# A root per row block on ScalarE, and an earlier split of the first quarter of the turned heads

### What is the reference?

```python
def rmsnorm(x, g):
    xf = x.astype(jnp.float32)
    y = xf * lax.rsqrt(jnp.mean(xf * xf, axis=-1, keepdims=True) + EPS)
    return (y * g.astype(jnp.float32)).astype(x.dtype)
...
def diff_attention(xn, w_in, w_out, lq1, lk1, lq2, lk2, subln_g, layer_idx):
    ...
    o = rmsnorm(o, subln_g) * (1.0 - lam_init)
    return o.reshape(B, S, H * dv) @ w_out
...
def reference(...):
    for i in range(DEPTH):
        ...
        h = rmsnorm(x, norm_mix[i]) * (1.0 + sc_a) + sh_a
        ...                      # y: diff_attention in layer 0, retention in layer 1
        x = x + g_a * y
        h = rmsnorm(x, norm_ffn[i]) * (1.0 + sc_f) + sh_f
        x = x + g_f * moe(h, ...)
    return rmsnorm(x, final_norm)
```

### Which lines change?

ScalarE takes the root of each row block on its own, right behind that block's squares, with the division by D as its scale and EPS as its bias from a new tile `eps`; the operation on VectorE that made the mean is gone. VectorE takes the reciprocal of one block, scales that block, then does the other; in the final norm too, where the wait for the gain moves ahead of the roots. In the first layer ScalarE evicts and rounds quarters 0 and 1 of the turned heads ahead of the high part of the second output weight tile, and quarter 2 behind it; VectorE takes the low part of quarter 0 ahead of the copy of the last head.

```diff
--- before.py
+++ after.py
@@ -128,6 +128,7 @@
         ret_s = sb("ret_s", [P, T + P])
         ss = sb("ss", [P, 16])
         rs = sb("rs", [P, 16])
+        eps = sb("eps", [P, 1])
 
         banks = [ctx.enter_context(nc.psum_tensor(f"bank{i}", [P, 512], F32)) for i in range(8)]
         mod_dram = nc.dram_tensor("mod_dram", [DEPTH, 6, D], F32, kind="Internal").ap()
@@ -243,8 +244,8 @@
             sem(n) for n in ("w_hi", "w_lo", "rw_rounded", "rw_split", "oT_full", "oT_hi", "oT_split"))
         rows0_turned, rows_stored = sem("rows0_turned"), sem("rows_stored")
         gates_in, gate1_in, last_gain = sem("gates_in"), sem("gate1_in"), sem("last_gain")
-        sumsq, meansq, root, h_ready, h_turned, hT_act, hT_dve, hT_rounded, hT_split = (
-            sem(n) for n in ("sumsq", "meansq", "root", "h_ready", "h_turned", "hT_act", "hT_dve", "hT_rounded", "hT_split"))
+        eps_set, sumsq, root, h_ready, h_turned, hT_act, hT_dve, hT_rounded, hT_split = (
+            sem(n) for n in ("eps_set", "sumsq", "root", "h_ready", "h_turned", "hT_act", "hT_dve", "hT_rounded", "hT_split"))
         proj_done, proj_out = sem("proj_done"), sem("proj_out")
         scored, s_ready, exp_done, a_ready, a_turned, aT_ready, pv_done, o_ready = (
             sem(n) for n in ("scored", "s_ready", "exp_done", "a_ready", "a_turned", "aT_ready", "pv_done", "o_ready"))
@@ -594,8 +595,10 @@
                         act.wait_ge(x_new, TC * (n - 1) + tc + 1)
                     nc.scalar.activation(h[:, tc, :], X[:, tc, :], ACT.Square, accum_out=ss[:, tc:tc + 1]
                                          ).then_inc(sumsq, 1)
-                act.wait_ge(meansq, n + 1)
-                nc.scalar.activation(rs[:, 0:TC], ss[:, 0:TC], ACT.Sqrt).then_inc(root, 1)
+                    if n == 0:
+                        act.wait_ge(eps_set, 1)
+                    act.wait_ge(sumsq, TC * n + tc + 1)
+                    nc.scalar.activation(rs[:, tc:tc + 1], ss[:, tc:tc + 1], ACT.Sqrt, scale=1.0 / D, bias=eps[:, 0:1]).then_inc(root, 1)
                 norms[0] += 1
 
             def evict_hT():
@@ -811,14 +814,16 @@
             square_o(13)
             round_w("mix_out", 0, 0)
             evict_aT(15)
+            evict_oT(0)
+            round_oT(0)
             release_ada(8)
             square_o(14)
+            evict_oT(1)
+            round_oT(1)
+            square_o(15)
             round_w("mix_out", 0, 1)
-            for m in range(3):
-                evict_oT(m)
-            square_o(15)
-            for m in range(3):
-                round_oT(m)
+            evict_oT(2)
+            round_oT(2)
             act.wait_ge(o_meansq, 2)
             nc.scalar.activation(last_heads(rs), last_heads(ss), ACT.Sqrt).then_inc(o_root, 1)
             mixer_out(0, 0)
@@ -1379,6 +1384,7 @@
                 steps[0] += 1
                 dve.wait_ge(dve_step, steps[0])
 
+            nc.vector.memset(eps[:, :], EPS).then_inc(eps_set, 1)
             dve.wait_ge(c_silu, 1)
             nc.vector.tensor_copy(cb[:, :, :], cs[:, :].unsqueeze(2).to_broadcast([P, KD, 32])).then_inc(cb_ready, 1)
 
@@ -1386,13 +1392,13 @@
 
             def norm_root(last=False):
                 n = norms[0]
-                dve.wait_ge(sumsq, TC * (n + 1))
-                nc.vector.tensor_scalar(ss[:, 0:TC], ss[:, 0:TC], 1.0 / D, EPS, ALU.mult, ALU.add).then_inc(meansq, 1)
-                dve.wait_ge(root, n + 1)
-                step(nc.vector.reciprocal(rs[:, 0:TC], rs[:, 0:TC]))
-
-                if not last:
-                    for tc in range(TC):
+                for tc in range(TC):
+                    dve.wait_ge(root, TC * n + tc + 1)
+                    step(nc.vector.reciprocal(rs[:, tc:tc + 1], rs[:, tc:tc + 1]))
+                    if last:
+                        nc.vector.scalar_tensor_tensor(out=h[:, tc, :], in0=X[:, tc, :], scalar=rs[:, tc:tc + 1],
+                                                       in1=gains[:, 4, :], op0=ALU.mult, op1=ALU.mult).then_inc(h_ready, 1)
+                    else:
                         nc.vector.tensor_scalar(h[:, tc, :].rearrange("t (k p) -> t k p", k=KD),
                                                 X[:, tc, :].rearrange("t (p k) -> t k p", k=KD), rs[:, tc:tc + 1], None, ALU.mult
                                                 ).then_inc(h_ready, 1)
@@ -1718,10 +1724,11 @@
             keep_o(14)
             later_rows(8)
             low_part("mix_out", 0, 0)
+            low_oT(0)
             keep_o(15)
+            low_oT(1)
             mean_squares(last_heads, DA_ITEMS)
-            for m in range(3):
-                low_oT(m)
+            low_oT(2)
             dve.wait_ge(o_ready, DA_ITEMS)
             normalize_o(last_heads, slice(DA_HEADS - 2, DA_HEADS), 2)
             low_part("mix_out", 0, 1)
@@ -1799,11 +1806,8 @@
             dve.wait_ge(gate1_in, 16)
             update_x(2, ((first_rows_out, 2), (out_done, 12)))
             moe(1)
+            dve.wait_ge(last_gain, 16)
             norm_root(last=True)
-            dve.wait_ge(last_gain, 16)
-            for tc in range(TC):
-                nc.vector.scalar_tensor_tensor(out=h[:, tc, :], in0=X[:, tc, :], scalar=rs[:, tc:tc + 1], in1=gains[:, 4, :],
-                                               op0=ALU.mult, op1=ALU.mult).then_inc(h_ready, 1)
 
 
 # ---- launch: one core; inputs and outputs as the reference has them ----
```

### What did one profiled run look like?

The page is one execution under the profiler, slowest core; times in us unless marked ns, Lnnn a source line. Parts: engine busy times, 40 slices in busy tenths (PEclk is TensorE's granted clock), DMA queues, the critical chain, the costliest instruction groups (busy, mean ns, idle before and its releaser), DMA issues.

```text
span 1432.9 us, 32974 instructions
## 1 busy us (share of the span) xinstructions
PE 1327.3 (93%) x12029; PEld 876.8 (61%) x12030; DVE 550.7 (38%) x1226; ACT 446.3 (31%) x885; POOL 207.0 (14%) x663
## 2 busy tenths in 40 slices
PE   4999789999999999998799999799999999999996
PEld 2878566555555555554499998665555555555553
DVE  2556565332223323232533455553332323322333
ACT  3443452222222222221444454522222222222222
POOL 8200102111111111111000000011111111111110
PEclk9999999999999999999899999899999999999998
DMA  9999995999999999999995434449999999999994
GB/s 352 350 382 398 407 368 209 422 420 422 421 422 423 421 421 422 423 421 421 377 290 185 168 118 147 162 175 421 421 421 421 422 421 422 422 422 421 422 422 199
DMA packets 113338, 516.06 MB, mean 360 GB/s; under 512 B 9632, under 2 KB 46624, under 8 KB 63360
## 3 DMA queue, kind: packets, MB, share of 16 engines
q1 hardware_dynamic: 109920, 509.64, 88.8%
q0 software_dynamic: 2656, 3.49, 0.9%
q10 hardware_dynamic: 704, 2.10, 0.4%
HBM read 514.10 MB, written 1.09 MB: 360 GB/s over the span
## 4 chain that ended last, share of the span: by engine, by line
PE 71%; DMA 9%; DVE 5%; SPq 5%; ACT 5%; issue 3%; POOL 1%; ACTq 1%; DVEq 0%; POOLq 0%
PE bank L933 18%; PE bank L1115 15%; PE bank L1118 8%; PE bank L1136 8%; PE bank L1050 6%; DMA ring<-in_exp_w_dram 6%; PE bank L1091 5%; PE bank L1142 4%; SPq L346 3%; DMA ring<-in_da_w_in_dram 2%; PE bank L908 2%; DVE arena L1573 1%; ACT arena L711 1%; PE bank L1125 1%; SPq L349 1%
## 5 line engine op out<-in xcount | busy, mean ns | idle before, releaser
L1115 PE MATMUL bank<-ring,arena 128*64 128x512 f32 x768 | 176.9, 600 | 11.4 <-DMA ring<-in_exp_w_dram 11.4
L1091 PEld LDWEIGHTS bank<-arena 128*128 128x128 bf16 x3264 | 142.1, 98 | 55.5 <-issue 55.0
L1050 PE MATMUL bank<-arena_r 128*128 128x512 f32 x560 | 161.3, 418 | 3.0 <-DVE arena_r L1585 3.0
L1585 DVE TENSOR_TENSOR arena_r<-bank,arena_r 128x512 fp32r<-128x512 f32 x136 | 94.1, 692 | 154.1 <-ACT arena_r L723 154.1
L1091 PE MATMUL bank<-arena 128*128 128x64 bf16 (+1 forms) x3264 | 151.8, 207 | 0.0
L716 ACT ACTIVATE arena<-bank 128x256 f32<-128x256 f32 (+1 forms) x68 | 22.6, 333 | 387.3 <-PE bank L1115 270.1
L723 ACT CAST arena_r<-bank 128x512 fp32r<-128x512 f32 x136 | 79.7, 586 | 189.4 <-PE bank L1136 124.8
L1050 PEld LDWEIGHTS bank<-arena_r 128*128 128x128 f32 x560 | 94.6, 188 | 60.2 <-issue 47.4
L542 POOL TENSOR_TENSOR arena<-arena,pass_base 128x2 f32 x136 | 23.6, 197 | 741.6 <-PE bank L1102 727.6
L933 PE MATMUL bank<-HH_r,ring_r 128*128 128x256 f32 x448 | 128.4, 287 | 0.0
L1115 PEld LDWEIGHTS bank<-ring,arena 128*64 128x64 f32 x768 | 56.0, 138 | 111.7 <-issue 111.1
(11 more groups left out here) (273 smaller groups left out, 2154.9 us busy)
## 6 DMA issues: line engine op xcount, KB each, us to landing
ring<-in_exp_w_dram SPq DMA_DIRECT2D x264, 1024.0 KB, 23.9
ring<-in_ada_w_dram SPq DMA_DIRECT2D x48, 1024.0 KB, 13.3
HH<-in_exp_w_dram SPq DMA_DIRECT2D x40, 1024.0 KB, 20.4
mods<-in_exp_w_dram SPq DMA_DIRECT2D x40, 1024.0 KB, 24.3
arena<-in_exp_w_dram SPq DMA_DIRECT2D x40, 1024.0 KB, 25.0
ring<-in_ret_w_in_dram SPq DMA_DIRECT2D x24, 1024.0 KB, 11.9
ring<-in_da_w_in_dram SPq DMA_DIRECT2D x12, 1024.0 KB, 17.2
ring<-in_ret_w_out_dram SPq DMA_DIRECT2D x8, 1024.0 KB, 4.9
```

Of the source, the lines that this page charges most:

```text
L1050: ins = nc.tensor.matmul(banks[4 + NH * tc + hf][:, :], S[:, P * tc:P * tc + P], y[:, r, 512 * hf:512 * hf + 512], start=False, stop=(last ...
L1091: ins = nc.tensor.matmul(banks[2 - 2 * half][:, P * kk:P * kk + 2 * W], parts[:, tc, r, P * (4 * half + kk):P * (4 * half + kk + 1)], Pg[: ...
L1115: ins = nc.tensor.matmul(banks[1][W * i:W * i + W, :], xg[:, k, W * i:W * i + W], w13[j][:, k, :, :], start=(k == 0), stop=(k == KD - 1))
L1585: nc.vector.tensor_tensor(y[:, 1, 512 * hf:512 * hf + 512], banks[hf][:, :], y[:, 0, 512 * hf:512 * hf + 512], ALU.subtract).then_inc(u[f" ...
```

### How long did it take before?

| | |
|---|---|
| time, median of 3 | 1436.48 us (1433.49 to 1436.8) |
| profiled execution's own time | 1434.63 us |
| its span | 1432.9 us |
| mean granted TensorE clock | 0.977 |
| busy share TensorE / VectorE / ScalarE / GpSimd | 93% / 38% / 31% / 14% |
| read from HBM | 514.10 MB |
| chain of waits: TensorE / DMA / VectorE / ScalarE | 71% / 9% / 5% / 5% |

### What happened to the run time?

About level: a run takes 0.46% less time than it did.

The changed kernel takes 1428.65 us (median of 5, 1427.55 to 1429.4), the kernel before on the same chip 1435.74 us (median of 5, 1433.49 to 1436.8). The ratio is 0.9954, with a 95% interval of 0.994 to 0.9968: 4.6 to 8.6 us less. The forecast was 1429.4 us.

The account below looks back on a forecast made before the run. TensorE was taken to set the pace, busy 93% of the span and 71% of the chain of waits. Gains of 2.4 + 1.0 + 1.35 + 1.0 + 1.4 = 7.2 us gave 1429.4 us, range 1426 to 1433.5.

Parts of the forecast that it names:

- The first output product: First output product: quarter 0 goes through ScalarE ahead of the second weight tile, TensorE starts 2.6 us earlier, counted as 2.4 us.
- The norm at the second layer's start: Second layer's first norm: the mean (0.18 us) and the first block's scaling (1.15 us) leave the path, 1.35 us gained.
- the final one: Final norm: the mean and the first block's scaling (1.28 us) leave the path, 1.4 us gained.
- The norms ahead of the expert stages: Norms before both expert stages: ScalarE holds up the squares, the added root costs about 0.3 us, leaving 1.0 us each.
- The first norm of all: First norm of the kernel: it lies behind loads and gives nothing.
- The gain survives the expert stages: Expert stages: loads stall ahead of each for want of free buffers, so their start moves with TensorE's and keeps the gain.
- The slower side: Second tile's later split delays the second output product, first expert stage's loads fall out of step: 1441 us; slower 0.03.

### Why was the prediction right, and where it was not?

**The cause.** The kernel became 7.1 us faster (4.6 to 8.6) because TensorE's first output product of the first layer starts 2.8 us sooner, and because the norm scales row block 0 while ScalarE still squares block 1. With the order of the heads alone the kernel took 2.6 us less than before, with the norms alone 3.2 us less. Over six traces the new head order shortens the stretch from the rounding of the first output weight tile to the update of the rows behind the mixer by 2.5 us. The stretch from the end of the first expert stage to the second layer's first projection goes from 13.09 to 11.76 us, and the tail behind the last update from 12.58 to 11.1 us.

**The first output product, forecast at 2.4 us: right in size.** The forecast had TensorE start at about 173.1, 2.6 us sooner; it started at 172.48, 3.2 us sooner, of which 2.8 us are the change's. The forecast read the old order as three quarters of the heads evicted, rounded and split before TensorE starts. All three were evicted, but TensorE waited only for the first quarter's high and low part (the first low part took 0.70 us from 174.84, the third ended at 176.74). The reason given for taking 0.2 us off was wrong too: the second weight tile's low part would come at about 180.5, just as the first product ends. That low part ended at 179.69, 1.2 us ahead of the product's end at 180.90. What takes part of the gain back is TensorE's clock. It stood idle from about 170.3 to 172.5, the granted clock was 0.50 (1.2 GHz) from 171.4 to 178.2, and the product took 8.4 us; in three other traces with the new order it took 7.4 to 8.0 us, in the two with the old one 7.2 and 7.8. The means are 7.8 and 7.5 us, so of the 2.8 us some 2.5 were left. With extra turns in the idle time the clock stayed at 1.00 (2.4 GHz) and the product took 5.8 us; only then did the second tile's low part hold the second product, by 1.1 us. The Trainium skill says in "TensorE: Matmul & The Clock Gate", Part 1, that the slower clock is the default and activity releases it, and that the number of slow matmuls in one kernel differs from run to run. Both agree with these traces: the clock fell while TensorE stood idle and came back during the product, and products of the same operands took 7.2 to 8.4 us.

**The norm at the second layer's start, forecast at 1.35 us, and the final one, at 1.4 us: right where they act.** Up to the next stage's first instruction, or the end, they gained 1.33 and 1.48 us. The forecast put both on two things, the mean (0.18 us) and the scaling of block 0 (1.15 and 1.28 us). With one root for both blocks but without the mean, the stretches came back to 12.98 and 12.55 us. So the mean's part is only 0.11 and 0.03 us, as the root with scale and bias takes 0.29 us where the plain one took 0.20; at the final norm 0.07 us more passed between that root and the reciprocal. Nearly all is the split into blocks. The forecast took for granted that what is gained at the second layer's first projection lasts. From that projection to the update behind the mixer the three traces without split norms took 203.5 us in the mean and the four with them 204.1. The difference arises in the first 96 matmuls (13.2 to 13.8 us in the three, 13.5 to 14.5 us in the four), with the granted clock at 0.50 for 3.4 to 3.8 us of them in the three and for 3.4 to 6.3 us in the four. In the changed kernel's own trace it is 0.1 us. Whether the earlier start or chance makes it is not shown.

**The norms ahead of the expert stages, forecast at 1.0 us each: mis-sized.** The step that failed is that only the added root of the first block, about 0.3 us, would be lost there. The router's first product came 0.5 us sooner in each stage (11.00 to 10.48 and 12.36 to 11.83 us behind the update). Before, TensorE's turns set the first eviction, and ScalarE was free for it only 0.63 us earlier (its table's first use ended at 208.17, the eviction began at 208.81). After, the roots, the rounding of a shared tile of 1.90 us and the table load of 1.28 us end last. Moved behind the eviction, this work let the router's product start 1.2 us sooner in the first stage. The Trainium skill gives in "ScalarE: Activation LUTs", What ACT_TABLE_LOAD costs, about 1.28 us for the load and about 1.38 us for a drain. The load agrees; no drain shows, as the load began 0.02 us behind the rounding and the next operation 0.02 us behind the load, so the switch cost 1.30 us here.

At the end of the routing this 0.5 us is hard to see. The stretches from the update to the last shared product are 31.03 us in the mean of the three kernels without split norms and 30.68 in that of the three with them and nothing moved behind the eviction, and 32.14 against 32.08 in the second stage, with single values 1.2 us apart. What hides it is the length of the router's product: 3.8 us in the one case where the clock was at 1.00 throughout it, 5.6 us in the two where it was at 0.50 throughout, and between these in the others. With that product taken out, the second stage's stretch is 27.3 to 27.4 us without split norms and 26.9 with them, the first stage's 25.8 to 26.4 and 25.5. So 0.5 us is gained, and in these traces longer router products took 0.2 and 0.4 us of it back, which leaves about 0.35 and 0.05 us in the means.

**The first norm of all, forecast at nothing: right as far as the traces tell.** Up to the rounding of the first output tile the four traces with split norms took 168.3 us in the mean and the three others 168.4, with single values 1.6 us apart.

**The gain survives the expert stages: right.** The forecast argued that loads pause ahead of each stage for want of buffers, so that their start moves with TensorE's. It does: the first expert loads behind the pause for the last shared product were issued 7.21 us behind that product's start before (at 238.96), after (235.86) and with the heads alone (236.34). The first stage took 469.55 us before, 469.52 us with the heads alone and 469.62 us after, the second 470.55 and 470.50 us. Had the loads set the end, heads alone would have gained nothing.

**The sum.** By the stretches it is 2.5 + 0.35 + 1.3 + 0.05 + 1.5 = 5.7 us, or 5.1 us with the 0.6 us that the second mixer was longer, where 7.2 us was forecast; the two halves measured give 5.8. The measured 7.1 us agrees with each of them within its interval of 4.6 to 8.6, but no stretch shows where the last 1.4 us and more would come from. So it is partly luck that the forecast of 1429.4 us lies so close to 1428.65: two of its five terms were 0.65 and 0.95 us too large.

**The slower side** that the forecast named, a second output product held up by its later tile, did not come: the second tile's low part ended 1.4 us before that product began.

### What carries over to other kernels?

Where a chain of small operations over several blocks ends in one operation for all of them, split it by block: the gain is the block work that goes beside the last block's input, not the operation that is saved. Before counting a gain on one engine, look how long ago each other engine that feeds the same step was free; the smallest of these margins (0.63 us here, of which 0.5 came) caps it. An earlier start on TensorE behind an idle stretch can be paid partly in a slower clock (2.8 us sooner at the start, 2.5 us at the end here), so judge it at the end of the product and not at its start.

### What did the runs show of the hardware?

- TensorE's low clock outlasted the idle time by far: in the changed kernel TensorE was idle for about 2.1 us, and the granted clock was 0.50 for 6.8 us (171.4 to 178.2), most of it in dense matmuls. With 25 small turns, whose results nobody reads, in and ahead of the idle time it stayed at 1.00, and the product took 5.8 us instead of 8.4.
- The first output product, with the same operands, took 7.4 to 8.4 us in the four kernels that have the new order and nothing added on TensorE.
- The first expert stage, with the same code and data, lasted 469.3 to 472.6 us over seven traces, the second 470.5 to 470.7 us. The length of the first goes with the time that the granted clock was 0.50 in it: 6.8 us in the four traces with 469.3 to 469.6 us, 10.2 us in the two with 470.8 and 471.3, 13.7 us in the one with 472.6. The second had no time at 0.50 in any of them. What brings the clock down there was not tried.
